# A wider first pass in the output stage, the first feed-forward weights fetched there, and the last norm moved into the feed-forward stage

**Trace summary.** The page is one execution under the profiler, slowest core; times in us unless marked ns, Lnnn a source line. Parts: engine busy times, 40 slices in busy tenths (PEclk is TensorE's granted clock), DMA queues, the critical chain, the costliest instruction groups (busy, mean ns, idle before and its releaser), DMA issues. The chain is left out here.

```text
span 2431.9 us, 32914 instructions
## 1 busy us (share of the span) xinstructions
PE 2121.2 (87%) x13005; PEld 1950.9 (80%) x13005; DVE 1231.1 (51%) x1951; ACT 674.0 (28%) x952; POOL 556.5 (23%) x411
## 2 busy tenths in 40 slices
PE   3999999964557897896969999999999999999993
PEld 3878999963445563695759999999999999999993
DVE  4526999357734762241534445443444454344456
ACT  3232112221123662113323222222222233222222
POOL 0111212243202431113022222222222222222223
PEclk7999999976767997898989999999999999999996
DMA  3202232221012004334211111111111111111104
GB/s 107 59 26 70 87 106 82 73 66 24 5 33 81 2 1 140 113 96 151 79 47 53 44 44 53 44 44 44 44 44 46 51 44 44 44 45 52 44 27 153
DMA packets 180905, 146.77 MB, mean 60 GB/s; under 512 B 27562, under 2 KB 157066, under 8 KB 180754
## 3 DMA queue, kind: packets, MB, share of 16 engines
q1 hardware_dynamic: 179482, 140.50, 19.0%
q0 software_dynamic: 1280, 4.20, 0.5%
HBM read 117.94 MB, written 25.82 MB: 59 GB/s over the span
## 5 line engine op out<-in xcount | busy, mean ns | idle before, releaser
L58 PE MATMUL ps<-g_xT_h,f_wh 128*128 128x344 f32 x1536 | 493.3, 321 | 18.1 <-POOL f_wl L2140 11.4
L58 PE MATMUL ps<-g_xT_l,f_wh 128*128 128x344 f32 x1536 | 491.9, 320 | 0.0
L58 PE MATMUL ps<-g_xT_h,f_wl 128*128 128x344 f32 x1536 | 491.6, 320 | 0.0
L2140 POOL TENSOR_TENSOR f_wl<-f_wst,f_wh 128x1024 fp32r<-128x1024 f32 x96 | 248.3, 2587 | 396.6 <-ACT f_wh L2187 396.6
L58 PEld LDWEIGHTS ps<-g_xT_h,f_wh 128*128 128x128 f32 x1536 | 289.5, 188 | 20.0 <-POOL f_wl L2140 11.5
L58 PEld LDWEIGHTS ps<-g_xT_h,f_wl 128*128 128x128 f32 x1536 | 289.7, 189 | 0.0
L58 PEld LDWEIGHTS ps<-g_xT_l,f_wh 128*128 128x128 f32 x1536 | 289.4, 188 | 0.0
L517 PE MATMUL ps<-g_hT_h,j_wh 128*128 128x344 f32 (+1 forms) x840 | 273.2, 325 | 0.1
L517 PE MATMUL ps<-g_hT_l,j_wh 128*128 128x344 f32 (+1 forms) x840 | 269.2, 320 | 0.0
L517 PE MATMUL ps<-g_hT_h,j_wl 128*128 128x344 f32 (+1 forms) x840 | 269.1, 320 | 0.0
L58 PE MATMUL ps<-f_gh,f_wh 128*128 128x344 f32 x768 | 247.6, 322 | 19.5 <-DVE g_fT L2278 19.5
(11 more groups left out here) (403 smaller groups left out, 3364.4 us busy)
## 6 DMA issues: line engine op xcount, KB each, us to landing
f_wst<-in_w_up SPq DMA_DIRECT2D x64, 512.0 KB, 4.1
j_wst<-in_w_in SPq DMA_DIRECT2D x34, 512.0 KB, 4.2
f_wst<-in_w_down SPq DMA_DIRECT2D x32, 512.0 KB, 3.5
d_gates<-j_ring SPq DMA_DIRECT2D x16, 516.0 KB, 3.0
m_gt<-d_gates SPq DMA_DIRECT2D x16, 516.0 KB, 4.8
n_x<-in_x_prompt SPq DMA_DIRECT2D x8, 512.0 KB, 8.1
a_v<-in_cache_v POOLq DMA_DIRECT2D x16, 256.0 KB, 7.3
a_k<-in_cache_k SPq DMA_DIRECT2D x16, 256.0 KB, 3.1
```

The source lines that it names most:

```text
L58: mm = pe.matmul(ps[0:m, 3 * slot + c, 0:CH], w[:, k, 0:m], x[:, k, c * CH:(c + 1) * CH], start=(first and k == 0 and n == 0), stop=(last ...
L2140: pool.tensor_tensor(wl[:, s, :], wst[:, s, :], wh[:, s, :].bitcast(F32), ALU.subtract).then_inc(w_lo, 1)
```

**Starting point.**

| | us |
|---|---|
| median of 3 runs | 2424.32 (2422.81 to 2431.02) |
| the profiled execution | 2433.86 |
| its span, first to last instruction | 2431.9 |
| TensorE busy, share of the span | 2121.2, 87% |
| VectorE | 1231.1, 51% |
| ScalarE | 674.0, 28% |
| GpSimd | 556.5, 23% |
| output stage, first transfer to last low half | 1095.5 to 1244.6 |
| feed-forward stage, its memset to the last sum | 1244.9 to 2380.3 |
| from there to the end of the span | 51.6 |

**Task.**

```python
def rmsnorm(x, g):
    inv = lax.rsqrt(jnp.mean(xf * xf, axis=-1, keepdims=True) + EPS)
    return (xf * inv).astype(x.dtype) * g

def conv_ffn(h, conv_prev, w_up, conv_w, conv_b, w_down):
    up = h @ w_up                                  # 1024 -> 8192
    ext = jnp.concatenate([conv_prev, up], axis=1) # 2 rows of state ahead
    acc = conv_b + ext[:, 0:t] * conv_w[0]
    for j in range(1, CONV_W):
        acc = acc + ext[:, j:j + t] * conv_w[j]
    a, b = jnp.split(acc, 2, axis=-1)
    out = (jax.nn.gelu(a) * b) @ w_down            # 4096 -> 1024
    return out, ext[:, -(CONV_W - 1):]

    # in the layer, behind attention and the state-space branch (yA, yB):
    merged = sigmoid(g_att) * (y_att @ w_att_out) + sigmoid(g_ssm) * (y_ssm @ w_ssm_out)
    x = x + rmsnorm(merged @ w_o, g_post_mix)
    f, conv_new = conv_ffn(rmsnorm(x, g_pre_ffn), conv_prev, w_up, conv_w, conv_b, w_down)
    x = x + rmsnorm(f, g_post_ffn)
```

**Change tried.** There are four parts.

1. The 20 transposes, two copies and four VectorE steps of the convolution's parameters and the samples' state, with their six transfers, go from `phase_out` to `phase_glu`. The transfers stand behind that stage's other loads in SP's queue, the rest behind each engine's last unit.
2. In `phase_out` the first pass takes three tiles (`LEAD = 3`; six banks), the turned tiles go to banks 6 and 7, and `xn` has two slots. A table says behind which tile's products each turn stands: turn 0 behind tile 3, then 1, 2, then 3 and 4 behind tile 6, 5 behind tile 7, and 6, 7 and 8 behind tile 8. High and low parts follow two tiles behind instead of one.
3. `FfnWeights` keeps the staging and split slots of the feed-forward weights from before `phase_out` on. SP loads the first two pieces behind the x of tiles 3 and 4, ScalarE makes their high parts in tiles 4 and 5, GpSimd the low parts. The memset of `g.fT` is gone: the first eight sums are copied instead of added.
4. `phase_final` is gone. Behind the loop, ScalarE squares each finished block of `g.fT` and scales it in place by the gain, VectorE adds the squares up over the blocks, nine matmuls with a column of ones sum them over the channels, and root and Newton steps are made once for all nine tiles. TensorE turns the tiles into three slots of two banks, and one VectorE instruction a tile multiplies by the root and adds x2. Five x2 tiles are loaded ahead, the other four when the store of the tile five before has landed. Eight of the ten transposes of `keep` stand ahead of the last down products.

The core of the diff:

```diff
+            for j in range(3):
+                sp.dma_start(cst[:, j, :], g.conv_w[j, :].rearrange("(t p) -> t p", p=P)).then_inc(conv_in, 16)
...
+            act.wait_ge(conv_turned, 1)
+            act.activation(g.cw[:, :, :].rearrange("p j t -> p (j t)"), ps[:, 7, 0:4 * FT], ACT.Copy)
...
+            pe.wait_ge(conv_in, 16 * 5)
+            pe.wait_ge(d_copied, H)
+            pe.wait_ge(sig, 3)
+            for j in range(4):
+                pe.transpose(ps[:, 7, j * FT:(j + 1) * FT], cst[:, j, :], g.ident[0:FT, 0:FT])
...
+        LEAD, YB = 3, 6
...
+                if i in (3, 4):
+                    g.ffn.load_first(sp, g, i - 3)
...
+            for j in range(2):
+                g.ffn.low_first(pool, j)
...
+                if i in (4, 5):
+                    g.ffn.high_first(act, i - 4)
                 act.wait_ge(z_done, i + 1)
+                if i == 8:
+                    high(6)
                 square(i, 0)
                 act.wait_ge(x2_done, i + 1)
                 square(i, 1)
-                if i:
-                    high(i - 1)
+                if 2 <= i < 8:
+                    high(i - 2)
+            high(7)
             high(8)
...
-                if i:
-                    low(i - 1)
-                if i == 3:
-                    sample_taps()
+                if i >= 2:
+                    low(i - 2)
+            low(7)
             low(8)
...
-                mm0, mm1 = products(0, k), products(1, k)
...
+                for i in range(LEAD):
+                    mm = products(i, k)
+                    if k == KD - 1:
+                        mm.then_inc(done, 1)
+            for i in range(LEAD, 9):
+                pe.wait_ge(z_done, i - 2)
                 for k in range(KD):
                     mm = products(i, k)
                 mm.then_inc(done, 1)
-                if i == 2:
-                    pe.wait_ge(conv_copied, 1)
-                    turn(0)
-                turn(i - 1)
-            turn(8)
+                for j in {3: (0,), 4: (1,), 5: (2,), 6: (3, 4), 7: (5,), 8: (6, 7, 8)}[i]:
+                    turn(j)
...
+    def high_first(self, act, j):
+        act.wait_ge(self.w_in[j], 16)
+        act.activation(self.wh[:, j, :], self.wst[:, j, :], ACT.Copy).then_inc(self.w_hi, 1)
...
+    def low_first(self, pool, j):
+        pool.wait_ge(self.w_hi, j + 1)
+        pool.tensor_tensor(self.wl[:, j, :], self.wst[:, j, :], self.wh[:, j, :].bitcast(F32),
...
-            pool.memset(g.fT[:, :, :], 0.0).then_inc(zero, 1)
             pool.memset(up[:, :, 0:2], 0.0).then_inc(zero, 1)
-            low(0, 0)
...
-            act.wait_ge(zero, 2)
-            high(0, 0)
+            act.wait_ge(zero, 1)
...
+                if isinstance(d, int) and d < 8:
+                    dve.tensor_copy(f, thirds(ps, m % 2)).then_inc(down_evac, 1)
+                else:
+                    dve.tensor_tensor(f, thirds(ps, m % 2), f, ALU.add).then_inc(down_evac, 1)
...
+            for i in range(NX):
+                load_x2(i)
+            sp.wait_ge(k_copied, 2)
...
+            for i, (t0, n) in enumerate(TILES):
+                sp.wait_ge(y_done, i + 1)
+                dst = g.y_prompt[t0:t0 + n, :] if i < NT else g.y_sample
+                sp.dma_start(dst, x2[0:n, i % NX, :]).then_inc(y_out[i % NX], 16)
+                if i >= 2 and i - 2 + NX < 9:
+                    sp.wait_ge(y_out[(i - 2) % NX], 16)
+                    load_x2(i - 2 + NX)
...
+            for m in range(KD):
+                act.wait_ge(down_evac, (NG2 - 1) * 8 + m + 1)
+                if m >= 2:
+                    act.wait_ge(sum_done, max(m - 2, 1))
+                act.activation(squares[:, m % 2, :], g.fT[:, m, :], ACT.Square).then_inc(sq_done, 1)
+                act.activation(g.fT[:, m, :], g.fT[:, m, :], ACT.Copy, scale=gcol[:, m:m + 1]).then_inc(scaled, 1)
+            act.wait_ge(ss_copied, 2)
+            act.activation(std[:, :], var[:, :], ACT.Sqrt).then_inc(std_done, 1)
...
             for m in range(8):
                 down((NG2 - 1) * 8 + m, m)
+                if m >= 2:
+                    add_squares(m - 1)
+            add_squares(KD - 1)
...
+            newton_rstd(dve, rstd[:, :], std[:, :], var[:, :], r_done, 0)
+            for i, (_, n) in enumerate(TILES):
+                dve.wait_ge(turned, i + 1)
+                dve.wait_ge(x2_in[i % NX], 16 * (i // NX + 1))
+                dve.scalar_tensor_tensor(out=x2[0:n, i % NX, :], in0=tile_cols(i), scalar=rstd[0:n, i:i + 1],
+                                         in1=x2[0:n, i % NX, :], op0=ALU.mult, op1=ALU.add).then_inc(y_done, 1)
...
+            pe.wait_ge(sum_done, KD - 1)
             for i, (t0, n) in enumerate(TILES):
+                mm = pe.matmul(ps[0:n, 6, i:i + 1], total[:, t0:t0 + n], ones[:, :], start=True, stop=True)
+            mm.then_inc(ss_done, 1)
+            pe.wait_ge(scaled, KD)
```

More of the change, by code:

```diff
@@ L1192, in phase_glu @@
         drow = sb("drow", [P, 2, DIST])
+        cst = sb("cst", [FT, 4, P])
+        sst = sb("sst", [FT, 2 * NS, P])
+        sc = sb("sc", [P, NS, 2, FT])
+        tmp = sb("tmp", [P, NS, FT])
+        conv_in, conv_turned, conv_copied, conv_step, row_out = (
+            sem(n) for n in ("conv_in", "conv_turned", "conv_copied", "conv_step", "row_out"))
         c_in, rel_ready, d_done, d_copied = (sem(n) for n in ("c_in", "rel_ready", "d_done", "d_copied"))
@@ L1273, in _ @@
                 mm.then_inc(done, 1)
+            pe.wait_ge(conv_in, 16 * 5)
[3 more added lines that the diff above has]
+                pe.transpose(ps[:, 7, j * FT:(j + 1) * FT], cst[:, j, :], g.ident[0:FT, 0:FT])
+            for r in range(2 * NS):
+                mm = pe.transpose(psf[:, r * FT:(r + 1) * FT], sst[:, r, :], g.ident[0:FT, 0:FT])
+            mm.then_inc(conv_turned, 1)
 def phase_attention(nc, g):
@@ L2086, in phase_ffn @@
         keep = sb("keep", [P, 10, FT])
-        w_in = [sem(f"w_in{i}") for i in range(2)]
-        w_hi, w_lo = sem("w_hi"), sem("w_lo")
+        NX = 5
+        gcol, ones = sb("gcol", [P, KD]), sb("ones", [P, 1])
+        x2 = sb("x2", [P, NX, D])
+        ss, var, std, rstd = (sb(n, [P, 9]) for n in ("ss", "var", "std", "rstd"))
+        squares = up[:, :, 2:2 + T]
+        total = acc[:, 0, :]
+        psf = ps[:, :, :].rearrange("p b c -> p (b c)")
+        gcol_in, sq_done, sum_done, scaled, ss_done, ss_copied, std_done, r_done, turned, y_done = (
+            sem(n) for n in ("gcol_in", "sq_done", "sum_done", "scaled", "ss_done", "ss_copied", "std_done", "r_done",
+                             "turned", "y_done"))
+        x2_in = [sem(f"x2_in{i}") for i in range(NX)]
+        y_out = [sem(f"y_out{i}") for i in range(NX)]
+        w_in, w_hi, w_lo = g.ffn.w_in, g.ffn.w_hi, g.ffn.w_lo
         up_done, up_evac, down_done, down_evac = (sem(n) for n in ("up_done", "up_evac", "down_done", "down_evac"))
@@ L2120, in load @@
                 sp.dma_start(dst, src).then_inc(w_in[s], 16)
-            for q in range(4):
+            for q in (2, 3):
                 load(q, q % 2, 0, q)
@@ L2216, in iteration @@
             def iteration(it, n, par, last=False):
-                high(it, 1)
+                if not isinstance(it, int) or it:
+                    high(it, 1)
                 for q in range(4):
@@ L2277, in down, with add_squares @@
                 f = as_thirds(g.fT[:, m, :])
-                dve.tensor_tensor(f, thirds(ps, m % 2), f, ALU.add).then_inc(down_evac, 1)
+                if isinstance(d, int) and d < 8:
+                    dve.tensor_copy(f, thirds(ps, m % 2)).then_inc(down_evac, 1)
+                else:
+                    dve.tensor_tensor(f, thirds(ps, m % 2), f, ALU.add).then_inc(down_evac, 1)
+            def add_squares(m):
+                dve.wait_ge(sq_done, m + 1)
+                if m >= 2:
+                    dve.wait_ge(sum_done, m - 1)
+                other = squares[:, 0, :] if m == 1 else total
+                dve.tensor_tensor(total, squares[:, m % 2, :], other, ALU.add).then_inc(sum_done, 1)
             def iteration(it, par, has_down):
@@ L2344, in _ @@
                     downs(j * 2 + (2 + e), j * 12 + job(2 + e, 4), (1 + e) % 2)
+            pe.wait_ge(kept_cols, FT)
+            for r in range(8):
+                mm = pe.transpose(ps[0:FT, 6 + r // 4, (r % 4) * P:(r % 4 + 1) * P], keep[:, r, :], g.ident[:, :])
+            mm.then_inc(k_turned, 1)
             downs(NG2, job(NG2, 0), 1, ups_before=False)
-            pe.wait_ge(kept_cols, FT)
-            pe.wait_ge(down_evac, (NG2) * 8)
-            for r in range(10):
-                bank, o = (6 + r // 4, (r % 4) * P) if r < 8 else (0, (r - 8) * P)
-                mm = pe.transpose(ps[0:FT, bank, o:o + P], keep[:, r, :], g.ident[:, :])
@@ new lines, in _ @@
+            pe.wait_ge(k_copied, 1)
+            for r in range(8, 10):
+                mm = pe.transpose(ps[0:FT, 7, (r - 8) * P:(r - 7) * P], keep[:, r, :], g.ident[:, :])
```

(7 more changed lines are left out.)

212 lines of the change are left out of this document (75 added, 137 removed).

**After the run.** The kernel now needs 1.5% less time.

The changed kernel takes 2390.05 us (median of 4 runs, 2386.23 to 2395.08), the kernel before beside it 2424.48: ratio 0.985, interval 0.9833 to 0.9867. Two more groups of runs, each on one chip with the kernel before, gave 0.9838 (0.9816 to 0.9861) and 0.9871 (0.9854 to 0.9888). The gain is 34.4 us by these medians (39.5 and 32.5 in the two other groups); 40.1 were forecast. 2390 lies inside the range of 2375 to 2396, but outside the narrower forecast of 2379 to 2388 that had a chance of 0.60. The profiled execution took 2390.16, its span is 2388.4.

What follows compares the result with a forecast made beforehand. TensorE was taken to bound nearly everything from the output stage on, losing time at the seams; +3.4 - 6.6 - 10.3 - 26.6 = -40.1 us off the median 2424.3 gave 2384, range 2375 to 2396.

Steps and rivals of the forecast that it cites:

- Part 1: End of the GLU stage: the moved transposes, copies and VectorE steps lengthen it by 3.4 us, range +2.5 to +6.
- Part 2: Output stage: with three tiles in the first pass it ends at 1238.0 against 1244.65, a gain of 6.6 us.
- with three tiles it no longer matters: Output stage, first pass: weight pieces ending some 4.3 us earlier don't count, since three tiles' products always end behind them.
- rival (b): Output stage: turns 1 and 4 each wait 3 us more for the norm chain, gain 0.6, total 2390; chance 0.12.
- About 1 more: Output stage, before turn 4: GpSimd's two new low halves beside VectorE's small steps add about 1 us.
- Part 3: Start of the feed-forward stage: memset gone and two first pieces ready, a gain of 10.3 us, between 9.5 and 10.6.
- Rival (d): Start of the feed-forward stage: first matmul still waits for load and halves, gain only 3, total 2391; chance 0.04.
- Part 4: Final norm after the last sum: a gain of 26.6 us, range 22 to 29, including +1.0 for transposes moved ahead.
- rival (a): Tail: transfers bound it, 6.1 MB at 250 GB/s taking 24.4 us, gain 20, total 2390; chance 0.13.
- wait for x2 by more than 2 each: Tail, last tiles: waits for x2 above 2 us each would mean the forecast fails.
- Rival (c): Tail: the 72 final transposes stay at half clock and take 17.7 us, total 2386; chance 0.05.
- Rival (e): Feed-forward loop: TensorE stays at 1.2 GHz, gain and margin gone from 95 us at that level on; chance 0.02.

Runs made afterwards that it cites:

- memset_back: The changed kernel with GpSimd's memset of fT put back and all sums added again, the two first pieces still prefetched: 2392.68 us, ratio 0.9857.
- x2_ahead_warm: The changed kernel with all nine x2 tiles loaded ahead and 15 unused filler products behind the last transposes of keep: 2383.36 us, ratio 0.9818.

**Why the prediction held, and where it did not.**

**The sum.** By stage lengths the edits give +3.1 - 7.2 - 10.5 - 1.5 (loop) - 22.9 = -39.0, against -40.1. The medians say -34.4, and -39.5 and -32.5 in the two other groups, so the sum of the stages lies within what the medians give from chip to chip. There is one trace of the kernel before, with a time 9.5 over its median. I took the 9.5 to be outside all terms. For some 5 of it the traces bear that out: the gate's stage starts at 711.98 in that trace, the latest of all fourteen, where the middle of the others is 706.6, and all share the code up to there. The rest of the 9.5 is open. So the forecast's 2384 was missed by 6 us although its terms sum to within 1 us of the stage lengths, and that closeness is in part luck: the tail fell 4.7 us short of its forecast, and the loop, which was to take 1.0 more for the transposes moved into it, took 1.5 less.

**Part 1** (+3.4): measured 3.1, from the traces alone, since no run undoes this part. The six transfers in SP's queue cost nothing in this trace: from the stage's first transfer to VectorE's last low half are 45.6 us, as before (45.5). The twelve other traces of changed kernels have 45.3 to 47.6.

**Part 2** (-6.6): measured -7.2, with the numbers on the way close: turn 1 waits 2.2 (2.1 forecast), turn 4 waits 4.0 (4.6), the fall of the clock behind it costs 1.7 (0.57 in a window of 4 us; 2.2 forecast), the tail behind the products 18.2 (18.1). But the cause was wrong. "At that point three tiles are done, where now the third is all to come" is true of the end of the first pass, and I put the stage's gain down to it. The run with two tiles has the same stage, 141.5. The gain is that of part 1's work leaving the stage. 4.6 of it are the pieces, which the prediction had worked out (last low half 4.3 sooner) and then dismissed with "with three tiles it no longer matters". 2.9 are the transposes and the two copies ahead of tile 0's square, which the prediction left out on this side. What the third tile wins is eaten by the late chain. The waits of rival (b) were in the sum already, near their size; the step that failed is that the stage was never counted through with two tiles and the transfers gone. The right size of this term is luck as far as its cause goes, and only the run that undoes one part could tell. "About 1 more" for the iterations beside GpSimd was right (10.1 against 8.95), though only 0.65 of it is the step of 0.16 beside GpSimd that took 0.81; the other 0.5 is ScalarE's high half of the prefetched piece standing ahead of the square.

**Part 3** (-10.3): measured -10.5 by the seam. "The memset is gone" was given beside the prefetch; with the prefetch in place it is worth nothing (memset_back). Rival (d) was wrong.

**Part 4** (-26.6, that is -27.6 in the tail and +1.0 ahead of it): measured -22.9 in the tail, so about -21.9 in all, at the edge of its range of -22 to -29. This is the term that was mis-sized, by three steps:

| step of the tail | forecast | measured |
|---|---|---|
| last sum to last addition of squares | 2.5 | 2.5 |
| narrow products | 1.4 | 3.0 |
| to VectorE's first tile | 2.0 | 2.0 |
| first tile to ninth, start to start | 15.8 | 17.7 |
| ninth tile's start to the end | 2.3 | 3.7 |

The narrow products stand behind a wait of 3.6 us at a granted clock of 0.66, and are two records each (2.07 us in the run with the filler, at 1.00). The reloads: I had the right mechanism, tile 5 waiting for its x2, but took 410 GB/s for a mix of stores and reloads that moves 330 on the mean with the engines 0.90 busy; that is rival (a) in part. Its 2390 is the time measured, but its -20 for part 4 is not. And I counted the last store's 2.3 from the start of VectorE's last instruction, which itself takes 1.27: a slip of arithmetic. The prediction's own sign of failure, tiles that "wait for x2 by more than 2 each", was met by two tiles of four.

**The clock.** Rival (c), transposes that stay at half clock, got 0.05 and was wrong but for the first 5 us: in the changed kernel the clock is 0.51 from 2366 to 2370 and 1.00 from 2370 to 2374, and in the run with the filler it is 1.00 from the narrow products to 2370. The Trainium skill (TensorE: Matmul & The Clock Gate, Part 4: PE-mode transpose) says that the full clock doesn't engage for transposes; by that rule the windows at 2363 and 2366 of x2_ahead_warm would not be at 1.00, so the trace disagrees. (The rows call these transposes MATMUL and don't show whether TensorE's transpose mode, of which the page speaks, is on.) Rival (e) did not show: the first 12 us of the loop have 0.84 (0.77 in the earlier trace rows), which is some 0.8 of the 1.5 us that the loop gave.

**To carry to other kernels.**

When several edits land in one stage, a right sum proves no cause: undo them one at a time before building on one. A wider first pass helps only if the chain that hangs on its first result can bear the later start, and then each step that waits for that chain wants a place worked out from when its input is there; a lag that is moved along with its producer frees nothing. At the end of a kernel, ask which of compute, reloads and stores is next when one goes: here the reloads cost 5.1 us and the fallen clock 2.1, and with both gone the stores keep the DMA engines full.
